# Layer two of an encoder on eight cores: the second query group's turn, its split by parity, smaller norm tables, and another PSUM bank for the gate

## The chip, the cores and the metric

The kernel runs on the 8 cores of one Trainium2 chip, in one launch and without traffic between the cores. Its time is the device time of the slowest core, in microseconds (us). TensorE is called PE in the rows, its weight load PEld, VectorE DVE, ScalarE ACT, GpSimd POOL and SyncE SP; a `q` behind the name is the engine's sequencer, which waits and issues.

## The reference, cut to what matters

Two sequences of 256 tokens go through the same two layers, with 1024 channels. A layer is a mixer of two attentions, a convolutional gated feed-forward part and a gated side input:

```python
def encoder_trunk(x, p, ...):
    x = layer_norm(x, ln0_g, ln0_b)
    for i in range(2):
        mix = hybrid_mixer(x, ...)          # h = x @ w_in; qa, ka, va, qb, kb, vb
        x = layer_norm(ALPHA * x + mix, ln1_g[i], ln1_b[i])
        ffn = conv_glu(x, ...)              # (gelu(conv3(x @ w_up, first half)) * second half) @ w_down
        gate = sigmoid(x @ w_ple_gate[i] + b_ple_gate[i])
        ple = p[i] @ w_ple[i]
        x = layer_norm(ALPHA * x + ffn + gate * ple, ln2_g[i], ln2_b[i])
    return x
```

The mixer has 8 query heads of width 64 in each of two groups: `qa` attends to all 256 tokens (with an RMS norm of queries and keys), `qb` to a window of 128 tokens on each side, with a sink in the softmax's denominator. Each group has 2 key and value heads. The outputs are RMS-normalised by group and multiplied by `w_out`.

## The kernel before

Four cores share a sequence. In the first layer each core computes all 256 rows. In the second, keys and values are still made for all rows, but queries, outputs and the feed-forward part only for the core's own `OWN` = 64 rows and the two neighbours that the convolution needs, together `R` = 66 rows.

One list of steps, `PLAN`, is written out by hand (`layer_1_steps` and `attention_steps` give its second half), and each of the five engines walks through it in order and emits its own share of each step. So the order of the list is the order of each engine's instructions, and an engine that waits holds up all that it has later in the list. The waits are semaphores, one `Signal` a kind of step. `fillers[g]` puts steps into round `g` of the attention loop, ahead of that round's turn of probabilities. A round `g` emits the scores of group `g + 1` (from round 3 on of `g + 2`), the maximum of `g`, the normalising of `g - 1` (VectorE's reciprocal, then GpSimd's product) and the exponential of `g`. Layer two has nine groups: four of `qa`, one (`NEAR`, number 4) with the neighbour rows of both, four of `qb`.

The steps of the stretch in question, with their lines:

- `win(1, "qb", 0)`: the product that makes the second query group, four quarters of `w_in` (L1586), into bank 7.
- `rotate`: the rotary turn of the group on VectorE (L1149, L1155, L1213), which reads that bank.
- `own_rows` and `own_copy`: TensorE turns the own rows back (L1647, eight turns), ScalarE copies them to `xo` (L936); the residual uses them long after.
- `rot_t`: TensorE turns the rotated group so that heads lie on partitions (L1674). For `qb` it begins with `keep_warm`, products of the identity with itself whose result nobody reads (L1596); `WARM[3]` is their number. Four rounds more (`WARM[4]`) stand ahead of the first `probs_t`.
- `qk_hi` and `qk_lo`: numbers are kept as two parts for the scores. ScalarE copies the upper part (L966 for the 64 own rows, L971 for the neighbour rows into `near_q`), VectorE subtracts it and keeps the remainder (L1293, L1300). Each takes even and odd heads separately, since these lie on different halves of the partitions.
- `scores` (L1694): group 4, the neighbour rows, needs `near_q` of both query groups.
- `outa`, `outb` (L1586): the output products from `o_own`; then `ln1`, whose result `xt1` turns and places (L1631).
- `gate` (L1591), then `up_rows` (L1872), `up_t`, `conv`, `glu`, and `down` (L1591) at the end.

Before a step writes a PSUM bank, TensorE waits for the last reader of the bank's holder; this `claim` stands ahead of everything that the step does. Banks 4, 5 and 7 hold the first parts of `up_rows`, bank 6 its last part.

The weights come as blocks of 512 KB in the order of use, all issued on SyncE's queue (L773). Each has a place in SBUF and is loaded when that place's former content has been used, so that TensorE's progress sets when a load is issued. The norm tables `ln_g` and `ln_b` are loaded in the same queue (`load_norm`, L780), each a row of 1024 numbers repeated on the partitions.

Of the kernel before, what the change touches and what calls it, by code (L numbers as in the profile page):

```python
# [17 lines left out]
F32 = mybir.dt.float32  # L18
# [38 lines left out]
LAST = 4  # L57
WARM = (0, 0, 8, 4, 4)
RAW = 5
# [124 lines left out]
def win(l, c, t, quarters=range(4)):  # L184
    return [("win", l, c, t, q) for q in quarters]
# [37 lines left out]
def qk_split(l, c, t):  # L223
    return [("qk_hi", l, c, t), ("qk_lo", l, c, t)]
# [41 lines left out]
def layer_1_steps():  # L266
    steps = 2 * [("split_next", 1)] + [("xt", 1, 0), ("ln2", 0, 1)] + 2 * [("split_next", 1)] + win(1, "kv", 0) + [("xt", 1, 1), ("rotate", 1, "kv", 0), ("own", 1)]
    steps += win(1, "kv", 1) + [("rotate", 1, "kv", 1), ("rot_t", 1, "kv", 0)] + qk_split(1, "kv", 0)
    steps += win(1, "qa", 0) + [("rotate", 1, "qa", 0), ("rot_t", 1, "kv", 1)] + qk_split(1, "kv", 1)
    steps += win(1, "qb", 0, (0, 1, 2)) + [("rot_t", 1, "qa", 0)] + qk_split(1, "qa", 0) + [("own_rows", 1), ("own_copy", 1)]  # L270
    steps += win(1, "qb", 0, (3,)) + [("rotate", 1, "qb", 0)]
    fillers = {1: [("rot_t", 1, "qb", 0), ("qk_hi", 1, "qb", 0)], 2: [("qk_lo", 1, "qb", 0)], GROUPS[1] + 1: [("p_t", 1), ("p_split", 1)]}

    for i, step in enumerate(outa(1)):
        fillers.setdefault(GROUPS[1] + min(i, 3), []).append(step)
    fillers.setdefault(GROUPS[1] + 4, []).extend([("outa_add", 1, n, 0) for n in range(2)])
    steps += attention_steps(1, fillers)

    steps += [("outb", 1, 0, 0), ("outb", 1, 0, 1), ("ln1", 1, 0), ("ple", 1, 0, 0), ("xt1", 1, 0), ("scaled", 1)]
    return steps + [("gate", 1, 0, 0, q) for q in range(4)]  # L280
# [86 lines left out]
def banks_of():  # L367

    banks, turns = {}, 0
    for step in PLAN:  # L370
# [31 lines left out]
        elif l == 1 and (kind == "ple" or (kind == "gate" and step[4] == 0)):  # L402
            banks[step] = (HEAD + (kind == "gate"),)
        elif kind == "ple" or (kind == "gate" and step[4] == 0):
# [34 lines left out]
def encoder(nc, x_seq, p_seq, p_own, weights, vectors, rows, columns, rope, mask, select, place, y_own):  # L439
    with ExitStack() as ctx:  # L440
# [3 lines left out]
        def signal(name, *kinds, only=lambda step: True):  # L444
            return Signal(ctx, nc, name, [s for s in steps_of(*kinds) if only(s)])
# [137 lines left out]
        tables_cleared = landing("tables_cleared")  # L583

        near_made = signal("near_made", "qk_lo", only=lambda s: s[1] == 1 and s[2] != "kv")
        heads_out = signal("heads_out", "heads_hi", only=lambda s: s[1] == 1)
# [181 lines left out]
        def _(sp):  # L768
# [9 lines left out]

            def load_norm(first, sem):
                sp.dma_start(ln_g[:, :], bcast(vectors[first])).then_inc(sem, 16)  # L780
                sp.dma_start(ln_b[:, :], bcast(vectors[first + 1])).then_inc(sem, 16)

# [15 lines left out]
            for s in LOADS[RAW:]:  # L798
# [20 lines left out]
                if s == AT[1, "gate", 1, 0]:  # L819
                    sp.wait_ge(*ln_done.after(("ln2", 0, TT - 1)))  # L820
                    load_norm(7, norm1_landed[1])
                if s == AT[1, "up", 2, 0, 0]:
# [83 lines left out]
        def _(act):  # L906
            for step in PLAN:
# [46 lines left out]
                elif kind == "qk_hi":  # L954
# [4 lines left out]
                    if c == "kv":  # L959
                        act.activation(k_split[:, :, 0, :, t * P:(t + 1) * P], k_rows(bank), ACT.Copy).then_inc(qk_hi.sem, 1)  # L960
                        if l == t == 1:
                            act.activation(sink_e[0:1, 0, 0:1], zero[0:1, :], ACT.Exp)
                    else:
                        for odd in range(2):
                            src, half, heads = q_rows(c, odd, bank, ROWS[l])
                            ins = act.activation(queries(l)[half, heads, q_cols(l, t)], src, ACT.Copy)  # L966
                        if l == 1:
                            act.wait_ge(tables_cleared, 1)
                            for odd in range(2):
                                src, dst = near_rows(c, odd, bank, slice(HD * odd, HD * odd + HD))  # L970
                                ins = act.activation(dst, src, ACT.Copy)  # L971
                        ins.then_inc(qk_hi.sem, 1)
                elif kind == "exp":
# [116 lines left out]
        def _(dve):  # L1090
# [154 lines left out]
            for step in PLAN:  # L1245
# [35 lines left out]
                elif kind == "qk_lo":  # L1281
                    c, t = step[2:]
                    (bank,) = BANKS[("rot_t",) + step[1:]]
                    dve.wait_ge(*qk_hi.after(("qk_hi",) + step[1:]))
                    if c == "kv":
# [3 lines left out]
                    else:  # L1289
# [5 lines left out]
                        ins.then_inc(qk_split_done.sem, 1)  # L1295
                        if l == 1:
                            for odd in range(2):
                                src, high = near_rows(c, odd, bank, slice(HD * odd, HD * odd + HD))
                                _, low = near_rows(c, odd, bank, slice(HD * (1 - odd), HD * (1 - odd) + HD))
                                ins = dve.tensor_tensor(low, src, high.bitcast(F32), ALU.subtract)  # L1300
                            ins.then_inc(near_made.sem, 1)
                elif kind == "max" and l == 1:
# [744 lines left out]
```

## Time and profile before

| | |
|---|---|
| time, median of 2 runs | 511.32 us (511.26 to 511.38) |
| the profiled execution's own time | 510.91 us |
| span of its slowest core (core 7) | 509.0 us |
| spans of cores 0 to 7 | 507.4, 503.6, 508.6, 504.0, 506.9, 505.6, 502.6, 509.0 us |
| mean granted clock of cores 0 to 7 | 0.986, 0.986, 0.979, 0.987, 0.986, 0.979, 0.986, 0.986 |
| moved by DMA | 108.57 MB, mean 213 GB/s |

The span is the time from a core's first instruction to its last; the profiled execution is one among several, and its own time is what compares with the runs. Where a row names a releaser in brackets, the time ahead of it is how long the engine had been idle. A granted clock of 1.00 is 2.4 GHz, of 0.50 is 1.2 GHz.

### The profile page before, as it was taken

The numbers are of one execution on the slowest core, as the hardware profiler recorded it, in microseconds if no ns is written. First come the engines' busy times: TensorE is split into PE (matmuls) and PEld (weight loads), VectorE is DVE, ScalarE is ACT, GpSimd is POOL, SyncE is SP. The second block draws the span as 40 slices with busy tenths as digits, with TensorE's granted clock in tenths as the row PEclk, the third lists the DMA queues.
The fourth block names the chain that finished last, engine by engine and source line by source line (L and its number), as shares of the span: only waits on it lengthen the run. The fifth ranks groups of instructions, "written<-read, shape, count | busy, mean of one in ns | idle before, by whom it ended". The sixth has DMA issues, their size and how long they took to land.

```text
span 509.0 us, 8544 instructions; the slowest of 8 cores (502.6 to 509.0 us)
## 1 busy us (share of the span) xinstructions
PE 465.1 (91%) x3307; PEld 364.3 (72%) x3307; DVE 241.9 (48%) x523; ACT 206.3 (41%) x393; POOL 241.3 (47%) x150
## 2 busy tenths in 40 slices
PE   3889667899999999999999999998988999999893
PEld 1677545678789999999999888887546445456662
DVE  4577587555848545433244612248465151031303
ACT  2454277554446546555555533322146010042200
POOL 3768669428599959686864454344114000000000
PEclk9999998799999999999999999999999999999998
DMA  7878313023545885565554575596999579999990
GB/s 227 249 242 280 102 43 100 25 82 116 174 158 175 245 287 194 182 207 170 202 167 168 168 243 171 165 362 235 320 331 366 192 258 260 297 360 338 314 335 22
DMA packets 31308, 108.57 MB, mean 213 GB/s; under 512 B 3665, under 2 KB 4897, under 8 KB 31269
## 3 DMA queue, kind: packets, MB, share of 16 engines
q1 hardware_dynamic: 31269, 108.04, 64.7%
q8 instruction: 26, 0.43, 0.3%
q14 instruction: 13, 0.11, 0.1%
HBM read 107.76 MB, written 0.26 MB: 212 GB/s over the span
## 4 chain that ended last, share of the span: by engine, by line
PE 74%; POOL 7%; DVE 6%; DMA 4%; ACT 3%; issue 3%; DVEq 1%; POOLq 1%; SPq 0%; ACTq 0%
PE ps L1556 16%; PE ps L1558 16%; PE ps L1557 16%; PE ps L1591 8%; PE ps L1586 6%; PE ps L1872 5%; POOL w_lo L901 5%; DMA raw<-in_weights_dram 4%; PE ps L1748 1%; DVE h_new L1454 1%; PE ps L1720 1%; POOLq L898 1%; ACT h_new L1075 1%; ACT probs L994 1%; PE ps L1867 1%
## 5 line engine op out<-in xcount | busy, mean ns | idle before, releaser
L901 POOL TENSOR_TENSOR w_lo<-raw,w_hi 128x1024 fp32r<-128x1024 f32 x77 | 188.4, 2463 | 70.5 <-ACT w_hi L915 69.2
L915 ACT ACTIVATE w_hi<-raw 128x1024 fp32r<-128x1024 f32 x94 | 98.9, 1056 | 87.1 <-PE ps L1558 64.8
L1557 PE MATMUL ps<-xt_lo,w_hi 128*128 128x256 f32 x352 | 99.6, 283 | 0.0
L1558 PE MATMUL ps<-xt_hi,w_lo 128*128 128x256 f32 x352 | 99.6, 283 | 0.0
L1556 PE MATMUL ps<-xt_hi,w_hi 128*128 128x256 f32 x352 | 99.6, 283 | 0.0
L1556 PEld LDWEIGHTS ps<-xt_hi,w_hi 128*128 128x128 f32 x352 | 67.6, 192 | 0.0
L1557 PEld LDWEIGHTS ps<-xt_lo,w_hi 128*128 128x128 f32 x352 | 67.6, 192 | 0.0
L1558 PEld LDWEIGHTS ps<-xt_hi,w_lo 128*128 128x128 f32 x352 | 67.6, 192 | 0.0
L1250 DVE TENSOR_TENSOR w_lo<-raw,w_hi 128x1024 fp32r<-128x1024 f32 x21 | 32.8, 1563 | 49.3 <-ACT w_hi L915 49.3
L858 POOL TENSOR_TENSOR ln_r<-ln_r,half_neg 128x1 f32<-128x1 f32 (+1 forms) x8 | 4.4, 554 | 108.8 <-DVE ln_r L1234 89.9
L1556 PE MATMUL ps<-w_hi,xt_hi 128*128 128x512 f32 x96 | 39.6, 412 | 7.1 <-DVE xt_lo L1272 3.3
L1445 DVE SCALAR_TENSOR_TENSOR h_new<-ps,cols,h_new 128x255 f32<-128x255 f32 x44 | 21.2, 481 | 38.9 <-ACT h_new L1067 37.2
L1558 PE MATMUL ps<-w_hi,xt_lo 128*128 128x512 f32 x96 | 38.5, 401 | 0.0
L1557 PE MATMUL ps<-w_lo,xt_hi 128*128 128x512 f32 x96 | 38.4, 400 | 0.0
L888 POOL TENSOR_TENSOR probs<-probs,den 128x512 f32<-128x512 f32 (+1 forms) x25 | 22.0, 888 | 31.6 <-DVE den L1341 31.6
L1558 PE MATMUL ps<-w_hi,h_lo 128*128 128x512 f32 x88 | 34.9, 396 | 0.0
L1556 PE MATMUL ps<-w_hi,h_hi 128*128 128x512 f32 x88 | 34.9, 396 | 0.0
L1557 PE MATMUL ps<-w_lo,h_hi 128*128 128x512 f32 x88 | 34.9, 396 | 0.0
L1082 ACT ACTIVATE h_new<-h_new 128x256 f32<-128x256 f32 (+1 forms) x28 | 11.6, 414 | 41.5 <-DVE h_new L1445 32.4
L1556 PEld LDWEIGHTS ps<-w_hi,xt_hi 128*128 128x128 f32 x96 | 18.6, 193 | 12.7 <-DVE xt_lo L1272 4.0
L1454 DVE SCALAR_TENSOR_TENSOR h_new<-ps,cols,h_new 128x64 f32<-128x64 f32 x44 | 9.5, 276 | 31.8 <-ACT h_new L1075 31.4
L1558 PEld LDWEIGHTS ps<-w_hi,xt_lo 128*128 128x128 f32 x96 | 18.6, 194 | 4.2
(234 smaller groups left out, 803.3 us busy)
## 6 DMA issues: line engine op xcount, KB each, us to landing
raw<-in_weights_dram SPq DMA_DIRECT2D x113, 512.0 KB, 4.3
raw_w<-in_weights_dram SPq DMA_DIRECT2D x36, 512.0 KB, 18.2
raw_h<-in_weights_dram SPq DMA_DIRECT2D x18, 512.0 KB, 13.8
raw_xt<-in_weights_dram SPq DMA_DIRECT2D x11, 512.0 KB, 17.4
raw_x<-in_weights_dram SPq DMA_DIRECT2D x6, 512.0 KB, 18.7
raw_p<-in_weights_dram SPq DMA_DIRECT2D x5, 512.0 KB, 9.3
ln_g<-in_vectors_dram SPq DMA_DIRECT2D x3, 512.0 KB, 6.8
ln_b<-in_vectors_dram SPq DMA_DIRECT2D x3, 512.0 KB, 9.5
```

Of the source, the lines that this page charges most:

```text
L888: pool.tensor_tensor(blocks, blocks, den_of(l, g).unsqueeze(2).to_broadcast([P, q, SEQ]), ALU.mult).then_inc(p_norm.sem, 1)
L901: pool.tensor_tensor(w_lo[:, RING_AT[s], :], landing_place(s), w_hi[:, RING_AT[s], :].bitcast(F32), ALU.subtract).then_inc(lo_pool.sem, 1)
L915: act.activation(w_hi[:, RING_AT[s], :], landing_place(s), ACT.Copy).then_inc(w_hi_done.sem, 1)
L1250: dve.tensor_tensor(w_lo[:, RING_AT[s], :], landing_place(s), w_hi[:, RING_AT[s], :].bitcast(F32), ALU.subtract).then_inc(lo_dve.sem, 1)
L1445: ins = dve.scalar_tensor_tensor(out=dst, in0=src, scalar=conv_w(l, 2 * a, j), in1=dst, op0=ALU.mult, op1=ALU.add)
L1454: ins = dve.scalar_tensor_tensor(out=dst, in0=ps[:, BANKS["up_t", l, a][0], first:first + OWN], scalar=conv_w(l, 2 * side, j), in1=dst, op ...
L1556: pe.matmul(out, a[0], b[0], start=first, stop=False, skip_group_check=loose)
L1557: pe.matmul(out, a[0], b[1], start=False, stop=False, skip_group_check=loose)
L1558: return pe.matmul(out, a[1], b[0], start=False, stop=last, skip_group_check=loose)
L1586: ins = pe.matmul(ps[0:R, bank, :], left[:, first + i, :], w[:, i, :], start=starts and i == 0, stop=stops and i == 1)
L1591: return [pe.matmul(ps[n * OWN:(n + 1) * OWN, bank, at], left, pair[n], start=first, stop=last) for n in range(2)]
L1872: ins = pe.matmul(ps[32 * c:32 * c + 32, bank, 0:width], xot[:, k, at:at + 32], w[:, ki, c * width:(c + 1) * width], start=first, stop=last)
```

## The change

Five things change, all in layer two. `own_rows` and `own_copy` move behind the fourth quarter of `qb`'s product. `qb`'s `rot_t` with `qk_hi`, and `qk_lo`, move one round earlier in the attention loop, and `WARM[3]` goes from 4 to 2. `qk_hi` and `qk_lo` of both query groups work on even heads first (own rows, then neighbour rows) and then on odd heads, and a new semaphore `even_hi` lets VectorE begin when ScalarE has done the even half. `load_norm` for `ln1` fills 66 partitions instead of 128. The gate's product goes to bank 3 (`SCORE + 1`) instead of bank 7 (`HEAD + 1`).

```diff
--- before.py
+++ after.py
@@ -55,7 +55,7 @@
 NEAR = HEADS // 2
 HEADS_AT = (NEAR - 1, NEAR, HEADS)
 LAST = 4
-WARM = (0, 0, 8, 4, 4)
+WARM = (0, 0, 8, 2, 4)
 RAW = 5
 RING = 6
 UP_SIZES = (8, 8, 4, 2)
@@ -267,9 +267,9 @@
     steps = 2 * [("split_next", 1)] + [("xt", 1, 0), ("ln2", 0, 1)] + 2 * [("split_next", 1)] + win(1, "kv", 0) + [("xt", 1, 1), ("rotate", 1, "kv", 0), ("own", 1)]
     steps += win(1, "kv", 1) + [("rotate", 1, "kv", 1), ("rot_t", 1, "kv", 0)] + qk_split(1, "kv", 0)
     steps += win(1, "qa", 0) + [("rotate", 1, "qa", 0), ("rot_t", 1, "kv", 1)] + qk_split(1, "kv", 1)
-    steps += win(1, "qb", 0, (0, 1, 2)) + [("rot_t", 1, "qa", 0)] + qk_split(1, "qa", 0) + [("own_rows", 1), ("own_copy", 1)]
-    steps += win(1, "qb", 0, (3,)) + [("rotate", 1, "qb", 0)]
-    fillers = {1: [("rot_t", 1, "qb", 0), ("qk_hi", 1, "qb", 0)], 2: [("qk_lo", 1, "qb", 0)], GROUPS[1] + 1: [("p_t", 1), ("p_split", 1)]}
+    steps += win(1, "qb", 0, (0, 1, 2)) + [("rot_t", 1, "qa", 0)] + qk_split(1, "qa", 0)
+    steps += win(1, "qb", 0, (3,)) + [("own_rows", 1), ("own_copy", 1), ("rotate", 1, "qb", 0)]
+    fillers = {0: [("rot_t", 1, "qb", 0), ("qk_hi", 1, "qb", 0)], 1: [("qk_lo", 1, "qb", 0)], GROUPS[1] + 1: [("p_t", 1), ("p_split", 1)]}
 
     for i, step in enumerate(outa(1)):
         fillers.setdefault(GROUPS[1] + min(i, 3), []).append(step)
@@ -400,7 +400,7 @@
         elif kind == "outb":
             banks[step] = ((2 * step[2] if l == 0 else SCORE) + step[3],)
         elif l == 1 and (kind == "ple" or (kind == "gate" and step[4] == 0)):
-            banks[step] = (HEAD + (kind == "gate"),)
+            banks[step] = (SCORE + 1 if kind == "gate" else HEAD,)
         elif kind == "ple" or (kind == "gate" and step[4] == 0):
             banks[step] = (HEAD + (step[2] * TILES[l] + step[3]) % 2,)
         elif kind == "up":
@@ -582,6 +582,7 @@
         own_copied = signal("own_copied", "own_copy")
         tables_cleared = landing("tables_cleared")
 
+        even_hi = signal("even_hi", "qk_hi", only=lambda s: s[1] == 1 and s[2] != "kv")
         near_made = signal("near_made", "qk_lo", only=lambda s: s[1] == 1 and s[2] != "kv")
         heads_out = signal("heads_out", "heads_hi", only=lambda s: s[1] == 1)
         win_act = signal("win_act", "rotate", only=lambda s: s[2] != "qb")
@@ -776,9 +777,9 @@
                 for n in range(2):
                     sp.dma_start(dst[n * OWN:(n + 1) * OWN, 0:512], v[n * 512:(n + 1) * 512].partition_broadcast(OWN)).then_inc(sem, 16)
 
-            def load_norm(first, sem):
-                sp.dma_start(ln_g[:, :], bcast(vectors[first])).then_inc(sem, 16)
-                sp.dma_start(ln_b[:, :], bcast(vectors[first + 1])).then_inc(sem, 16)
+            def load_norm(first, sem, n=P):
+                sp.dma_start(ln_g[0:n, :], vectors[first].partition_broadcast(n)).then_inc(sem, 16)
+                sp.dma_start(ln_b[0:n, :], vectors[first + 1].partition_broadcast(n)).then_inc(sem, 16)
 
             sp.dma_start(x[:, 0, :], x_seq[0:P, :]).then_inc(x_landed[0], 16)
             sp.dma_start(first_rows[0:P:32, :], vectors[0:2].rearrange("a (h n) -> (a h) n", h=2)).then_inc(first_norm_landed, 16)
@@ -818,7 +819,7 @@
                     sp.dma_start(p_in[0:OWN, 0, :], p_own).then_inc(p_landed[1], 16)
                 if s == AT[1, "gate", 1, 0]:
                     sp.wait_ge(*ln_done.after(("ln2", 0, TT - 1)))
-                    load_norm(7, norm1_landed[1])
+                    load_norm(7, norm1_landed[1], R)
                 if s == AT[1, "up", 2, 0, 0]:
                     sp.wait_ge(*ln_done.after(("ln1", 1, 0)))
                     load_halves(ln_g, vectors[10], norm2_landed[1])
@@ -964,11 +965,13 @@
                         for odd in range(2):
                             src, half, heads = q_rows(c, odd, bank, ROWS[l])
                             ins = act.activation(queries(l)[half, heads, q_cols(l, t)], src, ACT.Copy)
-                        if l == 1:
-                            act.wait_ge(tables_cleared, 1)
-                            for odd in range(2):
+                            if l == 1:
+                                if odd == 0:
+                                    act.wait_ge(tables_cleared, 1)
                                 src, dst = near_rows(c, odd, bank, slice(HD * odd, HD * odd + HD))
                                 ins = act.activation(dst, src, ACT.Copy)
+                                if odd == 0:
+                                    ins.then_inc(even_hi.sem, 1)
                         ins.then_inc(qk_hi.sem, 1)
                 elif kind == "exp":
                     g = step[2]
@@ -1281,7 +1284,21 @@
                 elif kind == "qk_lo":
                     c, t = step[2:]
                     (bank,) = BANKS[("rot_t",) + step[1:]]
-                    dve.wait_ge(*qk_hi.after(("qk_hi",) + step[1:]))
+                    high = ("qk_hi",) + step[1:]
+                    if l == 1 and c != "kv":
+                        for odd in range(2):
+                            dve.wait_ge(*(qk_hi if odd else even_hi).after(high))
+                            src, half, heads = q_rows(c, odd, bank, ROWS[l])
+                            other = slice(HD * (1 - odd), HD * (1 - odd) + HD)
+                            ins = dve.tensor_tensor(q_own[other, heads, q_cols(l, t)], src, q_own[half, heads, q_cols(l, t)].bitcast(F32), ALU.subtract)
+                            if odd:
+                                ins.then_inc(qk_split_done.sem, 1)
+                            src, near = near_rows(c, odd, bank, half)
+                            _, low = near_rows(c, odd, bank, other)
+                            ins = dve.tensor_tensor(low, src, near.bitcast(F32), ALU.subtract)
+                        ins.then_inc(near_made.sem, 1)
+                        continue
+                    dve.wait_ge(*qk_hi.after(high))
                     if c == "kv":
                         at = slice(t * P, (t + 1) * P)
                         dve.tensor_tensor(k_split[:, :, 1, :, at], k_rows(bank), k_split[:, :, 0, :, at].bitcast(F32),
@@ -1293,12 +1310,6 @@
                             ins = dve.tensor_tensor(queries(l)[other, heads, q_cols(l, t)], src,
                                                     queries(l)[half, heads, q_cols(l, t)].bitcast(F32), ALU.subtract)
                         ins.then_inc(qk_split_done.sem, 1)
-                        if l == 1:
-                            for odd in range(2):
-                                src, high = near_rows(c, odd, bank, slice(HD * odd, HD * odd + HD))
-                                _, low = near_rows(c, odd, bank, slice(HD * (1 - odd), HD * (1 - odd) + HD))
-                                ins = dve.tensor_tensor(low, src, high.bitcast(F32), ALU.subtract)
-                            ins.then_inc(near_made.sem, 1)
                 elif kind == "max" and l == 1:
                     g = step[2]
                     k, b = heads_of(g)
```

## Rows read from the trace of the kernel before

**Rows 1.** The page of the profile: its first line, and TensorE's row of part 1.
```profile
span 509.0 us, 8544 instructions; the slowest of 8 cores (502.6 to 509.0 us)
...
PE 465.1 (91%) x3307; PEld 364.3 (72%) x3307; DVE 241.9 (48%) x523; ACT 206.3 (41%) x393; POOL 241.3 (47%) x150
```

**Rows 2.** The chain of waits, core 7, 375 to 386: start us, us, what.
```profile
375.59 0.88 PE ps L1647 x8
...
380.49 1.16 PE ps L1596 x8
...
381.93 0.38 ACT q_own L966
...
383.11 0.42 DVE q_own L1293
...
384.50 1.43 PE ps L1694 x10
```

**Rows 3.** Timeline of VectorE, core 7: start us, us, line, out<-in; idle before, releaser.
```profile
377.70 0.35 DVE L1300 TENSOR_TENSOR near_q<-ps,near_q 64x8 fp32r<-64x8 f32 x2
378.22 0.69 DVE L1149 TENSOR_TENSOR turned<-ps,rope_sb 66x512 f32<-66x512 f32 x1 [0.17 <-PE ps L1586]
```

**Rows 4.** Timeline of ScalarE, core 7.
```profile
375.62 0.77 ACT L966 ACTIVATE q_own<-ps 64x256 fp32r<-64x256 f32 x2 [3.24 <-PE ps L1674]
376.41 0.37 ACT L971 ACTIVATE near_q<-ps 64x8 fp32r<-64x8 f32 x2
376.80 1.02 ACT L936 ACTIVATE xo<-ps 66x1024 f32<-66x1024 f32 x1
380.87 0.47 ACT L983 ACTIVATE probs<-ps,neg_max 128x256 f32<-128x256 f32 x1 [3.05 <-DVE neg_max L1311]
```

**Rows 5.** Line 780, which issues a norm table: ns min/median/max, first and last start us.
```profile
L780 SPq DMA_DIRECT2D ln_g<-in_vectors_dram x3: 428/429/464, 33.6 to 353.2; - x3
```

**Rows 6.** Busy table, core 7: engines' us (x), granted clock, DMA share, GB/s.
```profile
415.00:420.00 5.00, 4.97 (x30) 2.92 (x32) 1.07 (x2) 1.53 (x3) 0.00 (x0) 1.00 0.48 173
485.00:494.00 9.00, 9.00 (x86) 6.03 (x84) 0.43 (x2) 0.31 (x1) 0.00 (x0) 1.00 1.01 373
```

**Rows 7.** Timeline of TensorE, core 7, at the first up product.
```profile
425.06 6.68 PE L1872 MATMUL ps<-raw_w,xot 128*32 128x256 f32 x120 [1.02 <-DVE gates L1419]
```

**Rows 8.** Timeline of SyncE, core 7: the last weight load's issue.
```profile
481.09 1.04 SPq L773 DMA_DIRECT2D raw_xt<-in_weights_dram  x1
```

**Rows 9.** DMA issues, core 7, that load alone: count, size, us to landing.
```profile
raw_xt<-in_weights_dram SPq DMA_DIRECT2D x1, 512.0 KB, 16.4
```

**Rows 10.** Instructions on tile raw_xt, core 7, 495 to 501; columns as rows 5.
```profile
L1591 PEld LDWEIGHTS ps<-raw_xt,h_own x24: 137/137/137, 497.3 to 500.1; 128*64 128x64 f32 x24
```

**Rows 11.** Timeline of TensorE, core 0, at the last weight blocks.
```profile
496.66 0.65 PE L1591 MATMUL ps<-raw_xt,h_own 128*64 128x256 f32 x4 [0.57 <-DMA raw_xt<-in_weights_dram]
```

**Rows 12.** Busy table, core 7, two stretches; columns as rows 6.
```profile
91.60:98.20 6.60, 6.60 (x27) 5.04 (x23) 2.14 (x12) 3.14 (x12) 2.89 (x4) 0.50 0.01 2
389.30:393.20 3.90, 2.58 (x53) 2.00 (x53) 2.20 (x13) 2.80 (x13) 1.29 (x3) 1.00 1.02 416
```

**Rows 13.** Busy table, core 0, two stretches.
```profile
83.50:380.00 296.50, 290.26 (x1833) 251.75 (x1832) 154.22 (x270) 142.61 (x235) 178.54 (x92) 1.00 0.62 199
390.70:394.00 3.30, 3.30 (x14) 1.27 (x12) 0.43 (x1) 0.00 (x0) 0.29 (x1) 0.50 0.92 355
```

**Rows 14.** Timeline of TensorE, core 7: first output product, placing.
```profile
393.19 1.90 PE L1586 MATMUL ps<-raw,o_own 128*66 128x512 f32 x4 [0.46 <-issue]
...
415.03 2.00 PE L1631 MATMUL ps<-place_sb,xo 66*128 66x67 f32 x16 [0.42 <-DVE xo L1117]
```

**Rows 15.** Timeline of TensorE, core 0: neighbour scores, first output product, placing.
```profile
381.29 1.19 PE L1694 MATMUL ps<-k_split,near_q 128*128 128x256 f32 x8 [1.20 <-DVE near_q L1300]
...
389.97 2.98 PE L1586 MATMUL ps<-raw,o_own 128*66 128x512 f32 x4 [0.46 <-issue]
...
413.40 2.00 PE L1631 MATMUL ps<-place_sb,xo 66*128 66x67 f32 x16 [0.42 <-DVE xo L1117]
```

## Prediction

> **What bounds the kernel now.** The profiled execution took 510.91 us; its slowest core, core 7, spans 509.0 us [rows 1], so 1.9 us lie outside the span. The median of the runs shown is 511.32, 0.41 above this execution; I work out the change on core 7 and take it off the median. I read the page first, then the chain of waits through the edited stretch, then the timelines of VectorE and ScalarE there, then the busy table of the tail, and last the clock of each core.
>
> The page says that TensorE is busy for 91% of the span [rows 1]. That is an average. In the edited stretch the reader should see in the chain of waits that TensorE is not the bound: from 378.22 [rows 3] to 384.50 the chain goes through the rotation of the second query group on VectorE, the keep-warm rounds and the turn on TensorE, the upper copies on ScalarE, the remainders on VectorE, and back to TensorE at the score product of the neighbour rows (384.50), which needs all of it [rows 2]. A microsecond taken from this chain arrives there in full, since TensorE has only scores, warming and one turn to do meanwhile.
>
> **The change, part by part.** (1) The eight turns of the own rows leave the place ahead of the fourth quarter of the second group's product. They take 0.88 us there [rows 2], and the rotation, which waits for that product, starts at 378.22 [rows 3]: the product comes 0.88 earlier. VectorE must be ready too: its remainders of the first group end at 378.05 now [rows 3] and would hide most of this. The split by parity moves them: ScalarE's even pair (one wide copy and one near copy, half of 0.77 and of 0.37) is done at 376.2 instead of all four at 376.8 [rows 4], and VectorE's four subtractions need 1.2 us (2 x 0.42 [rows 2], 0.35 for the other two [rows 3]); from 376.2 they end at 377.45. The rotation then starts at 377.5: 0.72 us earlier. The bounds are 0.17, if the split gives nothing (VectorE's end at 378.05 decides), and 0.88. The own rows' turns now run until 378.2, and their copy on ScalarE, 1.02 us [rows 4], ends near 379.3. Queued behind it there is the first exponential, which can start at 380.15 (380.87 [rows 4] less 0.72): covered by 0.8 us.
>
> (2) Two of four keep-warm rounds go. They stand behind the wait for the rotation, since the bank is claimed ahead of them, so all of their 1.16 us lies on the chain [rows 2]; half is 0.5 to 0.58, and I take 0.5. The upper copies, which start at 381.93 when the turn is done, then start at 380.7.
>
> (3) The turn and the upper copies move one group earlier. On TensorE the third score product now runs behind the turn, some 0.3 us (1.43 for the ten matmuls of that width, two of them a score [rows 2]), inside the idle time before 384.50. On ScalarE one exponential instead of two stands ahead of the upper copies; from 380.15 it takes about 0.55 and ends as the turn ends. So this part earns nothing itself and costs nothing, but it makes room for part 2. Behind the copies now waits the second exponential, and behind VectorE's remainders the third maximum. By my count the fourth group's reciprocal comes 0.3 us late against everything else, and its normalised rows are needed about a microsecond after they are made; uncovered it would cost that 0.3.
>
> (4) The split by parity for the second group. Now VectorE starts after all four copies, 1.18 us after the first (381.93 to 383.11 [rows 2]), and ends 1.24 later. Split, it starts after 0.57 us, works 0.6 on the even pair, finds the odd pair copied at 1.15, and is done 1.82 us after the first copy instead of 2.42: 0.6 us. The bounds are 0, if the odd copies are held up, and 0.6.
>
> Together the neighbour scores start 0.72 + 0.5 + 0.6 = 1.82 us earlier, at 382.7; from the bounds, 0.7 to 2.0. Late next at that place would be TensorE's own work (two scores, four keep-warm rounds, one turn), which by the same rows ends near 382.3. I take 1.82.
>
> (5) The norm tables of the second layer are loaded to 66 rows instead of 128. They are issued at 353.2 [rows 5] and used just ahead of 415, so 60 us hide them, and the stream that they lighten runs at 0.48 of its capacity at 415 to 420 [rows 6], so no backlog carries on to the end. Nothing; the bounds are 0.1 us either way.
>
> (6) The gate's product in bank 3 instead of 7 removes the wait of 1.02 us ahead of the first up product [rows 7]: TensorE no longer waits for VectorE's reading of the gate. The bank's former holder, the output product, is done before the gate can begin.
>
> **Where part 6 goes.** In the tail the weight stream is full: share 1.01 at 373 GB/s in 485 to 494 [rows 6]. The last weight block is issued at 481.09 [rows 8] and lands 16.4 us later [rows 9], at 497.5. Its tile is the third of three in that buffer, which TensorE walks through twice, with four loads of another tile between: 27 steps from 497.3 to 500.1 [rows 10], 0.104 each, so that it comes to the third tile eight steps on, at 498.13. That leaves 0.63 us. Core 0 has no room at all: its TensorE waits 0.57 us for this landing [rows 11]. Since the stream fills up only when the gate frees buffers (0.48 before that), it moves with the gate's start. So core 7 keeps what the gate's start gains, and adds at most 0.63 of part 6's 1.02. The bounds of the addition are 0 and 1.02.
>
> **The clock.** Between 389.30 and 393.20 the last groups leave TensorE busy for 2.58 of 3.9 us [rows 12]; this weak stretch is the same work on every core. On three of the eight cores (0, 1 and 6; core 0 stands for them) the granted clock is at its lower level, 1.2 GHz (0.50), for over 3.3 us right after it [rows 13]; on five, 7 and 2 among them, it stays at 2.4 GHz. From the first output product to the placing of the rows the spared core 7 takes 415.03 - 393.19 = 21.84 us [rows 14], core 0 413.40 - 389.97 = 23.43 [rows 15]: the fall costs 1.6 us. Since program and weak stretch are the same, its place against the clock's own history must decide. On core 7 the clock last rose at about 98.3 (0.50 until 98.20 [rows 12]) and the neighbour scores start 286 us later; the other four spared cores lie within 0.5 us of that. On core 0 it rose before 83.5 [rows 13] and the scores start at 381.29 [rows 15], 298 us later; on the other two, 292. The change moves this by 1.8 us on all cores at once, so those that are spared together leave their place together. The Trainium skill, "TensorE: Matmul & The Clock Gate", Part 1, says that the monitor's window runs free and does not start anew with a kernel; by that rule a fall can come or go when work is merely shifted, as these eight cores show. Two rounds of warming less, and about 1.5 us less idle time before the scores, leave the weak stretch itself unchanged.
>
> **Forecast and rivals.** Three of eight cores fall now; that both of the slowest (core 7, and core 2, which is within half a microsecond of it) are spared would by that share have a chance of 0.63 x 0.63 = 0.4. I forecast that a slowest core gets a fall of 1.6 us: gain 1.82 - 1.6 + 0.63 = 0.85, so 511.32 - 0.85 = **510.5 us** (chance 0.55).
>
> Rival A, no fall on the slowest cores: 1.82 + 0.63 = 2.45, 508.9 us (0.27). For it speaks that they are spared today; against it, that they leave that place.
>
> Rival B, the stream decides earlier: it does not move with the gate, and only the room of 0.63 is gained, 510.7 us without a fall (0.08). The share of 0.48 speaks against it.
>
> Rival C, the change does not do what it says: the split by parity gives nothing (0.7 remains of parts 1 to 4) and a fall takes 1.6: -0.7 + 1.6 - 0.63 is 0.3 slower, 511.6 us (0.06).
>
> Rival D, slower: the clock falls on a slowest core for twice as long behind the weak stretch, as it does on core 7 from 91.60 to 98.20 [rows 12]. At 1.6 us for each 3.3 this costs 3.2, and -1.82 + 3.2 - 0.63 gives 0.75 slower, 512.1 us. It decides from a loss of 2.45, some 5 us at the lower level (0.04). Against it speaks that the products after the weak stretch are dense.
>
> **How the numbers follow.** All cases lie within 2%, which is about what a measurement of this kernel can tell from no change; for over 2% (10.2 us) either way no row gives a mechanism, so faster 0.01, same 0.98, slower 0.01. The range takes in the forecast, rivals A and B and their unknown terms (0.3 below, 0.6 above): 508.6 to 511.3.
>
> **What would show it.** In the profile after: the rotation of the second group 0.7 us sooner behind the first group's upper copies; four matmuls instead of eight ahead of its turn; VectorE's first remainder about 0.6 us after the first upper copy; no wait for the gate's reading; TensorE waiting for landed blocks at the end on most cores; and the granted clock at 0.50 behind the weak stretch on core 7 or 2. I am wrong if the slowest cores stay at 1.00 there (then 508.9), or if the last block lands as late as now.

## The result, and the profile after

The changed kernel took 521.85 us (median of 11 runs, 519.8 to 530.1) beside 511.32 for the kernel before in the same measurement (10 runs, 509.1 to 519.7): a ratio of 1.0202, 95% interval 1.0171 to 1.0233. The prediction had 510.5. Three of those ten runs of the kernel before took 518.2 to 519.7 us and one 514.3; their clocks are not on record. In four later measurements, on chips 0, 11, 7 and 15, the same changed kernel took 508.08, 516.71, 519.82 and 508.76 us (medians), beside 509.6 to 510.9 for the kernel before. Executions in which a whole die shows a lowered clock through most of the program (534 to 565 us) occur with the kernel before as well as with the change, and are left out below unless named.

The profiled execution of the change took 521.42 us; its slowest core is core 2. The page first, its first line and TensorE's row (answers to [rows 1]):

```profile
span 519.6 us, 8536 instructions; the slowest of 8 cores (509.8 to 519.6 us)
...
PE 481.8 (93%) x3303; PEld 370.0 (71%) x3303; DVE 245.3 (47%) x523; ACT 206.1 (40%) x393; POOL 241.6 (46%) x150
```

TensorE has four instructions less and is busy for 16.7 us more. The reader looks for the reason in the view of the cores' spans and clocks:

```profile
core 2: 519.6 us, clock 0.945
...
core 4: 509.8 us, clock 0.963
...
die 0 (median of its cores): 516.9 us, clock 0.951
die 1 (median of its cores): 516.8 us, clock 0.948
```

Before, the cores' means were 0.979 to 0.987. The busy table of core 2 shows where the clock is lost (columns as [rows 6]):

```profile
420.00:424.00 4.00, 4.00 (x38) 1.49 (x38) 0.69 (x1) 0.33 (x1) 0.00 (x0) 1.00 0.82 273
424.00:426.00 2.00, 2.00 (x39) 1.10 (x35) 1.39 (x2) 0.30 (x1) 0.00 (x0) 0.81 1.07 330
...
485.00:494.00 9.00, 9.00 (x84) 6.16 (x85) 3.38 (x14) 3.15 (x10) 0.00 (x0) 0.81 1.01 356
500.00:511.00 11.00, 11.00 (x87) 6.78 (x82) 0.86 (x2) 0.00 (x0) 0.00 (x0) 0.81 0.00 0
```

From 424 until the last product the granted clock is 0.81, a level between the two that the kernel before shows; all eight cores have it in this execution, each from somewhere between 422 and 426.2 on. Below it is called the level. The chain of waits shows its price on the last run of down products, 160 instructions in both kernels; first the kernel before, core 7, then the changed one, core 2:

```profile
483.29 17.44 PE ps L1591 x160
```

```profile
490.13 21.19 PE ps L1602 x160
```

That is 1.22 times as long. From the first up product to the last down product it is 500.73 - 425.06 = 75.67 us before and 511.32 - 422.80 = 88.52 after: 12.8 us lost in this stage, more than the whole difference.

Ahead of it the change did more than was forecast. The chain of core 2 (answers to [rows 2]) and the timelines of VectorE and ScalarE ([rows 3, 4]):

```profile
379.05 0.71 PE ps L1607 x4
379.76 0.25 PE ps L1685 x4
380.01 0.53 PE ps L1705 x4
380.53 0.89 PE ps L1607 x8
381.42 0.22 PE ps L1731 x2
...
381.69 1.43 PE ps L1705 x10
```

```profile
375.53 0.42 DVE L1293 TENSOR_TENSOR q_own<-ps,q_own 64x256 fp32r<-64x256 f32 x1 [1.27 <-ACT near_q L972]
...
376.39 0.17 DVE L1298 TENSOR_TENSOR near_q<-ps,near_q 64x8 fp32r<-64x8 f32 x1
376.77 0.69 DVE L1152 TENSOR_TENSOR turned<-ps,rope_sb 66x512 f32<-66x512 f32 x1 [0.21 <-PE ps L1597]
...
380.52 0.42 DVE L1293 TENSOR_TENSOR q_own<-ps,q_own 64x256 fp32r<-64x256 f32 x1 [0.34 <-ACT near_q L972]
...
381.38 0.17 DVE L1298 TENSOR_TENSOR near_q<-ps,near_q 64x8 fp32r<-64x8 f32 x1
```

```profile
375.06 0.38 ACT L967 ACTIVATE q_own<-ps 64x256 fp32r<-64x256 f32 x1 [3.24 <-PE ps L1685]
...
377.65 1.02 ACT L937 ACTIVATE xo<-ps 66x1024 f32<-66x1024 f32 x1 [1.67 <-PE ps L1658]
...
380.04 0.38 ACT L967 ACTIVATE q_own<-ps 64x256 fp32r<-64x256 f32 x1
```

The rotation starts as soon as the product is done; the first remainder starts 0.48 us after the first upper copy (1.18 before), and the remainders end at 381.55, while TensorE's own work (two scores, four keep-warm rounds, a turn of probabilities) lasts until 381.64. So TensorE's own work is now the last thing ahead of the neighbour scores, by 0.09 us.

The pause ahead of the up products is gone (answers to [rows 7]): the gate's last product runs into the first up product.

```profile
420.56 2.31 PE L1602 MATMUL ps<-raw_w,xot 128*64 128x512 f32 x9
422.80 7.84 PE L1883 MATMUL ps<-raw_w,xot 128*32 128x256 f32 x120
```

### The profile page after: what moved, and what is told of

Same layout as the page of the kernel before. It is cut to its first block, busy times and chain, and to the rows that moved or that the text cites. A ratio compares the mean times of both kernels' runs of the same rounds, so it can differ in the third digit from the quotient of the medians.

```text
span 519.6 us, 8536 instructions; the slowest of 8 cores (509.8 to 519.6 us)
## 1 busy us (share of the span) xinstructions
PE 481.8 (93%) x3303; PEld 370.0 (71%) x3303; DVE 245.3 (47%) x523; ACT 206.1 (40%) x393; POOL 241.6 (46%) x150
## 4 chain that ended last, share of the span: by engine, by line
PE 79%; POOL 6%; DMA 4%; DVE 3%; issue 2%; ACT 2%; DVEq 1%; POOLq 1%; SPq 0%; ACTq 0%
PE ps L1567 16%; PE ps L1569 16%; PE ps L1568 16%; PE ps L1602 10%; PE ps L1883 6%; PE ps L1597 6%; POOL w_lo L902 5%; DMA raw<-in_weights_dram 4%; PE ps L1759 1%; POOLq L899 1%; PE ps L1731 1%; PE ps L1878 1%; PE ps L1652 1%; PE ps L1629 1%; PE ps L1705 1%
```

## The experiments

All are compared with the kernel before on the same chip. A run "has the level" when both cores of at least one pair (0 and 1, 2 and 3, 4 and 5, 6 and 7) have a mean granted clock of 0.94 to 0.958, which is what 0.81 through the tail makes of it. The 0.81 itself was seen in two profiles, the one above and that of `after_third`; the other profiles fell on runs without the level, so in all other runs it is read from the mean clocks and the time.

**First set of runs (chip 0): which part brings the level?**

`a_bank7`, the changed kernel with the gate's bank put back:
```diff
-            banks[step] = (SCORE + 1 if kind == "gate" else HEAD,)
+            banks[step] = (HEAD + (kind == "gate"),)
```


> The changed kernel with the gate's product back in bank 7, so that TensorE again pauses for about 1.0 us between the gate and the first up product. Theory P (without that pause the granted clock falls to 0.81 on both dies as the up products begin, and stays there): the clock stays at 1.00 behind 420 and the time is 2 to 3 us below the kernel before, about 509. Rival Q (the fall comes from the denser stretch ahead, parts 1 to 4): still 0.81 and about 521 to 522.

`a_gap`, the changed kernel, but TensorE waits for the gate's last reading ahead of the first up product:
```diff
+                    if (i, v, q) == (0, 0, 0):
+                        pe.wait_ge(*gate_in.after(("gate", 1, 0, 0, 3)))
```


> The changed kernel, gate in bank 3, but TensorE waits ahead of the first up product until VectorE has read the gate, so the pause is back without the bank. Theory P: as with bank 7, clock 1.00, about 509. Rival B (the bank itself matters, not the pause): 0.81 and about 522.

`a_tables128`, the changed kernel with tables on all partitions:
```diff
-                    load_norm(7, norm1_landed[1], R)
+                    load_norm(7, norm1_landed[1])
```


> The changed kernel with the norm tables of layer two on 128 partitions again. Theory P: nothing changes, 0.81 behind 420 and 521 to 522. Rival T (the loads to 66 partitions change the weight stream and with it the tail): back to 509 to 511.

`b_bank3`, the kernel before with the gate's bank alone moved:
```diff
-            banks[step] = (HEAD + (kind == "gate"),)
+            banks[step] = (SCORE + 1 if kind == "gate" else HEAD,)
```


> The kernel before with the gate's product in bank 3 as its only edit. Theory P: the pause goes, the granted clock falls to 0.81 from the first up products on and the time rises to about 523. Rival Q: the clock stays at 1.00 and the time is 0 to 1 us below the kernel before, about 510.5.

Measured, beside 510.85 of the kernel before: `a_bank7` 509.51 (ratio 0.9964, 0.9942 to 0.9987), `a_gap` 509.50 (0.9972, 0.9947 to 0.9997), `a_tables128` 509.50 (0.997, 0.9946 to 0.9993), `b_bank3` 510.61 (0.9989, 0.997 to 1.0009). None of them has the level, so these runs do not tell the theories apart: they fit each part being needed, and they fit a chip that does not grant 0.81 here.

**Second set (chip 0): the unedited kernel, and the rest.** `after_same` is the changed kernel as it is.

> The changed kernel itself once more, without an edit, beside the three next. Theory T (the loads to 66 rows are needed for the fall to 0.81; taking them back gave 509.5): 0.81 behind 420 on both dies, 521 to 522. Theory P2 (pause gone and denser stretch and smaller loads only together): the same. Rival S (the fall belongs to the chip and the hour of the first measurement, where all runs of the changed kernel had it, and not to the kernel): clock 1.00 behind 420 and 509 to 510, as the three kernels that undo one part gave.

`b_turn` is the changed kernel with its tables and its bank put back, so parts 1 to 4 alone:
```diff
-                    load_norm(7, norm1_landed[1], R)
+                    load_norm(7, norm1_landed[1])
...
-            banks[step] = (SCORE + 1 if kind == "gate" else HEAD,)
+            banks[step] = (HEAD + (kind == "gate"),)
```


> The kernel before with parts 1 to 4 alone (order, two warming rounds, split by parity): tables on 128 rows and the gate in bank 7. All theories: clock 1.00 behind 420, 509 to 509.5, since the pause and the old loads are there; 2.2 us less until the neighbour scores, part of it lost again to falls to 0.50 behind the attention. A fall to 0.81 here would speak for rival Q of the first batch.

`b_tables66` is the kernel before with the change's `load_norm` and its 66 rows alone:
```diff
-                    load_norm(7, norm1_landed[1])
+                    load_norm(7, norm1_landed[1], R)
```


> The kernel before with the norm tables of layer two on 66 rows as its only edit. Theory T: the granted clock falls to 0.81 and the time rises by some 10 us, to about 521. Theory P2 and rival S: nothing changes, 510.5 to 511.

`a_tables80` is the changed kernel with 80 rows:
```diff
-                    load_norm(7, norm1_landed[1], R)
+                    load_norm(7, norm1_landed[1], 80)
```


> The changed kernel with the norm tables on 80 rows, a multiple of 16, instead of 66. If the number of rows matters because 66 rows spread over fewer DMA engines than 128 do, 80 rows behave as 128: clock 1.00, 509.5. If the smaller load matters by its size, it behaves as 66 rows. Rival S: 509.5 in any case.

Measured, beside 510.86: `after_same` **508.08** (0.9936, 0.9913 to 0.9959), `b_turn` 509.65 (0.9968, 0.9945 to 0.9991), `b_tables66` 510.11 (0.9989, 0.9974 to 1.0004), `a_tables80` 509.08 (0.996, 0.9945 to 0.9975). The unedited change, 2% slower in the first measurement, is 0.6% faster on this chip, at full clock in the tail. On this chip the 66 rows do not bring the level, alone or with the rest of the change; that they are not needed for it either is shown only by `a_tables128_again` below. Where or when it runs matters; whether the kernel does as well stayed open.

**Third set (chip 11).** The same sources as `after_same`, `a_bank7` and `a_tables128`, with more runs, and `x_twice`, which issues the up products of line 1883 twice, so that it computes doubled values:
```diff
-                                for c in range(4):
+                                for c, again in [(0, 0), (1, 0), (2, 0), (3, 0), (0, 1), (1, 1), (2, 1), (3, 1)]:
```


> The changed kernel once more, unedited. Theory S (the granted clock of 0.81 in the first measurement belongs to the chip as it was then, not to the change): no 0.81 in the profile, time 507 to 509 us, ratio to the kernel before 0.992 to 0.996. Theory L (the kernel sits on the edge of that level, and reaches it in some measurements and not in others): 0.81 again from the up products on in a good part of the runs, which are then 519 to 522 us and a ratio of 1.02.

> The changed kernel with the gate's product back in its old bank, so that TensorE pauses 1.0 us ahead of the up products. If the pause is worth what the rest of the tail lets through (0.63 us by the prediction), 0.3 to 0.7 us above the unedited changed kernel, ratio 0.995 to 0.997. Should the 0.81 level be there in this call, theory L says that the pause keeps this kernel out of it (no 0.81 here, 0.81 in the unedited one); theory S says both have it or neither.

> The changed kernel with the norm tables on all 128 partitions again. By the prediction this is worth nothing within 0.1 us: the same time as the unedited changed kernel in this call, ratio 0.992 to 0.996. If the narrower load does matter (the earlier calls had 509.5 with 128 rows and 508.1 with 66), 1 to 1.5 us above the unedited one.

> The changed kernel with each up product of the neighbour rows in four column groups issued twice in a row, the second time accumulating onto the first, so that their values are doubled and the output is not the reference's: the same dense stage, but with up to twice as many matmuls of that form, and TensorE no longer held up by the weights. Theory L (this load is close to what makes the chip grant 0.81): the level 0.81 shows up from about 420 us on, on some or all cores. Theory S (this chip in this state is far from it): 1.00 through the whole longer stage, and a time of 535 to 560 us, from 576 matmuls more of 0.08 us each to each of them hidden in part.

Measured, beside 509.56: `after_again` 516.71, with the level in 5 of 6 runs (515.6 to 521.2; the sixth 507.42). `a_tables128_again`: in 5 of 11 (516.5 to 517.8; the others 507.0 to 510.4). `a_bank7_again`: in 0 of 12, 508.31 (0.9974, 0.9957 to 0.9991). The kernel before: in 0 of 20. So the level comes back without the pause and stays away with it, on one chip and within one set: theory L (the kernel sits on the edge of the level) holds, theory S (the level belonged to the first measurement alone) falls. `x_twice` took 538.83 us and had the level in neither of its two runs, against what L expected of a longer dense stage: core 0 is busy for all of 415 to 440 there, at 1.00. Two runs don't settle why.

**Fourth set (chip 7): the pause, or the bank?** The same sources as `after_same`, `b_bank3` and `a_gap`, and `a_fill`, with seven products of the identity in place of the pause:
```diff
+                    if (i, v, q) == (0, 0, 0):
+                        keep_warm(7, HEAD + 1)
```


> The changed kernel, unedited, as the yardstick for whether this chip grants 0.81 at all. Theory L (without a pause of TensorE between gate and up products the clock goes to 0.81 in the tail): on a chip like the last one, about half of the runs or more have pairs of cores at a mean clock of 0.94 to 0.957 and take 515 to 522 us; the others 507 to 509. If the chip is like the first one of the study, none has, and the four kernels here tell nothing of it.

> The kernel before with the gate's bank alone moved: no pause, all else as before. Theory L: pairs of cores at a mean clock of 0.94 to 0.957 in about as many runs as the unedited changed kernel, those runs some 516 to 523 us, the others 510. Rival I (the earlier scores and the parity split are needed for it too): none, 510.0 to 511 us throughout.

> The changed kernel with the bank moved, but with TensorE waiting for the gate's last reading ahead of the first up product, so that the pause of 1.0 us is back. Theory L: no run with pairs of cores at 0.94 to 0.957, 508 to 509.5 us. Rival B (the bank itself, not the pause, matters): as many such runs as the unedited changed kernel, 515 to 522 us.

> The changed kernel with seven 128x128 products of the identity between gate and up products, about 1.0 us, in place of idle time. If only idle time helps, as many runs with pairs of cores at 0.94 to 0.957 as the unedited changed kernel has. If it is the load that must drop for a moment, and products of the identity are light, none, and 508 to 509.5 us. If it is the later start alone that matters (other cores further on), none as well.

Measured, beside 510.37: `after_third` 519.82, with the level in all 8 runs (516.1 to 521.5). `b_bank3_again` in 3 of 4 (519.9 to 521.3; the fourth 510.95). `a_gap_again` in 0 of 10, 509.02 (0.9976, 0.9963 to 0.9988). `a_fill` in 0 of 11, 510.56 (0.9997, 0.9979 to 1.0015); one of its runs took 517.62 with cores 6 and 7 at 0.93, which is lower than the tail alone makes it; what lowered it is open. The kernel before: in 0 of 18. The timelines of TensorE at the edited place, `a_gap_again` core 3, `a_fill` core 1, and `b_bank3_again` core 3:

```profile
421.55 1.89 PE L1602 MATMUL ps<-raw_w,xot 128*64 128x512 f32 x8
424.45 2.80 PE L1885 MATMUL ps<-raw_w,xot 128*32 128x256 f32 x48 [1.02 <-DVE gates L1430]
```

```profile
423.93 1.83 PE L1607 MATMUL ps<-ident 128*128 128x128 f32 x14
425.69 2.58 PE L1885 MATMUL ps<-raw_w,xot 128*32 128x256 f32 x44
```

```profile
423.78 2.31 PE L1591 MATMUL ps<-raw_w,xot 128*64 128x512 f32 x9
426.02 4.31 PE L1872 MATMUL ps<-raw_w,xot 128*32 128x256 f32 x76
```

`a_gap_again` and `b_bank3_again` both have the bank moved; only the one in which TensorE breaks off for 1.02 us has no run with the level (the profile of `b_bank3_again` fell on its one run without). And the kernel before gets the level from the bank alone. So on this chip it is the break that matters, not the bank and not the earlier scores. It need not be idle: identity products do as well, but they take 1.76 us here, and that eats the gain. Each of these breaks also starts the up products later; that the later start alone does it was not tried apart, but the cores' own starts differ by far more (415.15 to 422.80 in the first profile of the change), and all of them got the level.

`after_third` shows the level on one die only, in one execution. The spans and clocks of its cores, and the busy tables of core 0 and core 4:

```profile
core 0: 513.8 us, clock 0.952
...
core 4: 503.1 us, clock 0.986
...
die 0 (median of its cores): 513.6 us, clock 0.952
die 1 (median of its cores): 503.0 us, clock 0.983
```

```profile
440.00:460.00 20.00, 20.00 (x204) 9.12 (x198) 4.71 (x19) 5.30 (x12) 0.00 (x0) 0.81 1.00 351
```

```profile
440.00:460.00 20.00, 20.00 (x303) 10.92 (x305) 4.70 (x19) 6.14 (x15) 0.00 (x0) 1.00 1.01 353
```

TensorE is busy throughout in both. The counts, 204 and 303, differ by more than the clock, since core 4 reaches narrower products within the stretch. The same 96 up products from the tile `raw_h` take 6.51 us on core 0 and 5.39 on core 4, 1.21 times as long.

**Fifth set (chip 15): must the break lie ahead of the up products?** `a_fill_later` puts the seven identity products ahead of the second group of up products:
```diff
+                    if (i, v, q) == (1, 0, 0):
+                        keep_warm(7, HEAD + 1)
```


> The changed kernel, unedited, as the yardstick for whether this chip grants 0.81 in the tail: if it does, half of the runs or more have pairs of cores at a mean clock of 0.94 to 0.957 and take 515 to 522 us; if not, 507 to 509 us.

> The changed kernel with the seven identity products not ahead of the first up product but ahead of the second group of up products, some 20 us later. If the break has to lie at the start of the up products, or once the level is granted it is held: as many runs with pairs of cores at 0.94 to 0.957 as the unedited kernel beside it, 516 to 523 us. If a break anywhere gives the clock back: pairs with a mean clock of about 0.975 (0.81 for some 20 us only), 511 to 513 us. If it helps at any place beforehand as well: none, 508.5 to 510 us.

Measured, beside 510.37: `after_fourth` 508.76, with the level in 2 of 7 runs (517.3 and 518.6), the others 507.3 to 510.5 (0.9955, 0.9931 to 0.9979). `a_fill_later` 510.27 (0.9994, 0.9972 to 1.0015), with the level in none of 9. In a tenth execution (558.14 us), which is left out of the nine because die 1 ran at a lowered clock throughout, cores 2 and 3 of die 0 have 0.947 and 0.957 and spans of 517.6 and 517.0 us: the level, in spite of the later break. With 2 of 7 beside it the 0 of 9 is no proof either; whether the place of the break matters stays open.

All runs together, the number that have the level:

| chip | no break ahead of the up products | break there | kernel before |
|---|---|---|---|
| first measurement | unedited 12 of 12 | | clocks not on record (3 of 10 took 518.2 to 519.7 us) |
| 0 | unedited 0 of 5, `a_tables128` 0 of 8, `b_bank3` 0 of 10, `a_tables80` 0 of 9 | `a_bank7` 0 of 10, `a_gap` 0 of 10, `b_turn` 0 of 6, `b_tables66` 0 of 10 | 0 of 51 |
| 11 | unedited 5 of 6, `a_tables128_again` 5 of 11, `x_twice` 0 of 2 | `a_bank7_again` 0 of 12 | 0 of 20 |
| 7 | unedited 8 of 8, `b_bank3_again` 3 of 4 | `a_gap_again` 0 of 10, `a_fill` 0 of 11 | 0 of 18 |
| 15 | unedited 2 of 7, `a_fill_later` 0 of 9 (and the tenth) | | 0 of 14 |

Two versions beat the kernel before on both chips on which they ran, with the level in no run: the change with the gate's bank put back (0.9964 and 0.9974) and the change with the wait (0.9972 and 0.9976). At full clock the whole change is faster still, 508.08 on chip 0, but in three of the five measurements it loses that several times over.

## Why the prediction was wrong

**The step that failed is part 6.** The prediction costed the lost pause as a gain with "bounds of the addition" 0 and 1.02, none below nothing, and said that for over 2% "no row gives a mechanism". The mechanics were as described: the wait goes, and the up products start when the gate ends. But the pause was also TensorE's longest break ahead of and within the dense up and down products (on core 7 the next of over half a microsecond, 0.83, comes 48 us later), and without it the clock goes to 0.81 for the rest in some or all runs, in the first measurement and on three of the four later chips: 12.8 us lost in the first measurement, for 1.02 us of waiting saved. Shown, on chips 11 and 7, is that the break keeps the level away (0 of 33 runs with it, 21 of 29 without it, `x_twice` left aside), and on chip 7 that the bank alone brings it (3 of 4). For the first measurement the same cannot be said of the kernel before: three of its ten runs took 518.2 to 519.7 us, times at which later runs had the level (515.6 to 521.5). Why a break keeps the level away no run shows.

The Trainium skill, "TensorE: Matmul & The Clock Gate", Part 1, "Seeing it yourself", describes a peak-current limit that takes a die to 13/16 of the clock once three of its cores run dense products, and holds it while the load lasts. The level here agrees in size (0.81) and in duration (424 to 511 on core 2). By that rule the kernel before would be held at 13/16 in its tail as well; it was not, in 52 of 52 runs on the three later chips that grant the level. And the level comes by pairs of cores here, not by the die: in one run of `after_third` cores 2 and 3 have 0.943 and 0.947, cores 0 and 1 of the same die 0.987 and 0.974. The page's rule spoke against an edit that makes all cores' dense stage denser, and it was missing among the rivals. Rival D looked for a slower clock too, but in the weak stretch behind the attention, at 0.50.

**Parts 1 to 4: right in mechanism, too small.** From the first group's turn to the neighbour scores it is 384.50 - 375.34 = 9.16 us before and 381.69 - 374.77 = 6.92 after: 2.24 us gained, 1.82 predicted, and more than the 2.0 that the bounds allowed. From that turn to the rotation it is 2.88 before and 2.00 after, 0.88 instead of 0.72: ScalarE's pair of copies took 0.47 instead of 0.57, so that VectorE was free ahead of the product. Two rounds of warming were worth 0.45 (0.5 predicted). The split was worth 0.92 instead of 0.6: from the first upper copy to the neighbour scores 2.57 before, 1.65 after. That is beyond its bound of 0.6: VectorE starts 0.48 instead of 0.57 us after the first copy, and its four subtractions take 1.03 us together, where the prediction kept the 1.24 of the kernel before. `b_turn`, these parts alone, gives 0.9968, or 1.6 us.

**Part 5: nothing against it.** `b_tables66` has 0.9989, and its interval includes 1, though it is too wide to show the predicted 0.1 us. On chip 0 `a_tables128` took 1.4 us more than `after_same`, in another set; chip 11 does not repeat that: `a_tables128_again` takes 507.0 to 510.4 where it lacks the level, `after_again` 507.42.

**The tail without the level: a term was mis-sized.** The profile of `after_same` has 1.00 in the tail. Its core 4, the slowest; TensorE's timeline and the chain's last products:

```profile
382.33 0.95 PE L1705 MATMUL ps<-k_split,near_q 128*128 128x256 f32 x6
...
391.01 1.41 PE L1597 MATMUL ps<-raw,o_own 128*66 128x512 f32 x2 [0.46 <-issue]
...
414.47 2.00 PE L1642 MATMUL ps<-place_sb,xo 66*128 66x67 f32 x16 [0.42 <-DVE xo L1120]
...
423.42 6.68 PE L1883 MATMUL ps<-raw_w,xot 128*32 128x256 f32 x120
```

```profile
496.35 2.40 PE ps L1602 x20
```

Against core 7 before [rows 2, 7, 14]: scores 2.17 earlier; output product to placing 23.46 instead of 21.84, 1.62 lost; the pause, 1.02 gained; first up to last down product 75.33 instead of 75.67, 0.34 gained. The sum is 1.91, and the spans differ by 2.0. So the stream did not hold the tail back on this core: part 6 keeps its whole 1.02 here, not 0.63. The 0.34 may be a difference between cores, as this stage takes 74.7 to 75.7 us on the eight cores of the kernel before. Elsewhere it is longer: with TensorE running straight on, it takes 74.7 to 77.4 us on the cores of `b_bank3`, whose time (0.9989) does not show the 1.02. That the stream takes it there was not tested.

**The fall to 0.50: it came, but not as reasoned.** On core 2 of the first profile (answers to [rows 12, 13] and, for the time to the placing, 413.85 - 390.38 = 23.47, to [rows 15]):

```profile
390.90:394.10 3.20, 3.20 (x8) 1.01 (x8) 0.04 (x1) 0.00 (x0) 0.50 (x1) 0.50 0.96 344
```

The slowest core has this fall in each of the five profiles of the unedited change, and 15 of their 40 cores have it. The spared cores did not leave their place together, as was argued: in the first profile of the change core 2 alone has the fall. Before it was 3 of 8, so over the five profiles the share did not move: charging the full 1.6 us as a loss compared a fallen core with one execution in which the slowest had been spared.

Without the level the forecast of 510.5 was high too: 508.08 on chip 0, 2.8 below the kernel before (rival A had 2.45, without a fall). On core 4 the tail (1.36 instead of 0.63, the 0.34 included) and parts 1 to 4 (2.17 instead of 1.82) account for 1.1 of that miss. The profiled execution took 508.84, 0.8 above the median, and what the others gained beyond it was not traced.

## What to carry to other kernels

A wait of an engine ahead of a long dense stage on all cores can be what keeps the clock up. When it goes, read the granted clock of the stage behind it on every core, over several runs and chips, before the saved microsecond is counted. If the clock goes down, put the break back and measure again.

## What the runs showed of the hardware that was not expected

The level begins by pairs of cores at nearly one time and not with each core's own work. In the first profile of the change, by steps of half a microsecond, it begins at about 424.0 and 424.2 on cores 2 and 3, and at 426.0 and 426.2 on cores 4 and 5, though the up products start at 415.15 on core 4 and at 422.42 on core 5; on cores 0, 1, 6 and 7 it begins at 422.1 to 422.4. In `after_third` up products start at 417.51 on core 0 and 417.01 on core 2; the busy tables, core 0 and then core 2:

```profile
420.00:421.50 1.50, 1.50 (x36) 0.90 (x32) 0.50 (x1) 0.00 (x0) 0.00 (x0) 1.00 0.94 311
422.00:424.00 2.00, 2.00 (x37) 1.09 (x33) 0.00 (x0) 0.00 (x0) 0.00 (x0) 0.81 1.04 295
```

```profile
418.00:419.50 1.50, 1.50 (x36) 0.90 (x32) 0.88 (x2) 0.51 (x1) 0.00 (x0) 1.00 1.10 289
420.00:421.50 1.50, 1.50 (x32) 0.82 (x28) 0.01 (x1) 0.00 (x0) 0.00 (x0) 0.81 1.04 333
```

Measurements differ in it as much as kernels do: the unedited change had the level in 12 of 12, 0 of 5, 5 of 6, 8 of 8 and 2 of 7 runs. The chip of the first measurement is not on record, and each other chip was measured at one time, so chip and hour are not told apart. A ratio from one chip would have called this change 0.6% faster or 2% slower, both with an interval that excludes the other.
